# Block scores and value products over the later halves' columns only

**Profiler page.** How to read it: one execution, slowest core, us unless ns; L and a number is a source line. 1 busy time by engine, 2 the same in 40 slices (tenths; PEclk the granted TensorE clock), 3 DMA queues, 4 the chain that set the end, 5 groups by cost and what they waited for, 6 DMA issues and landing times.

```text
span 1767.0 us, 23227 instructions
## 1 busy us (share of the span) xinstructions
PE 1704.7 (96%) x9594; PEld 1484.4 (84%) x9594; DVE 1291.5 (73%) x1119; ACT 1039.1 (59%) x942; POOL 98.3 (6%) x85
## 2 busy tenths in 40 slices
PE   8999889999999999789999999999999999899997
PEld 7988778999999978678888888888888888788886
DVE  6636755444357347649988888888888888888897
ACT  4443333333334344257777777777777777777776
POOL 2001120000000011203200000000000000000200
PEclk9997989999999989899999999999999999999999
DMA  9549263443553513259999999999999999899994
GB/s 298 167 149 276 57 180 109 160 141 102 146 168 123 164 39 85 60 179 341 392 394 396 397 366 388 367 387 394 363 386 377 366 398 386 312 394 365 381 393 186
DMA packets 272616, 474.07 MB, mean 268 GB/s; under 512 B 41578, under 2 KB 103266, under 8 KB 272504
## 3 DMA queue, kind: packets, MB, share of 16 engines
q1 hardware_dynamic: 266432, 452.37, 71.9%
q10 hardware_dynamic: 3368, 12.75, 2.2%
q0 software_dynamic: 2704, 7.39, 1.5%
HBM read 454.69 MB, written 29.84 MB: 274 GB/s over the span
## 4 chain that ended last, share of the span: by engine, by line
PE 92%; DVE 5%; ACT 1%; issue 1%; DMA 0%; ACTq 0%; DVEq 0%
PE ps L1712 17%; PE ps L1713 17%; PE ps L2355 12%; PE ps L1707 9%; PE ps L1708 9%; PE ps L2376 6%; PE ps L1806 4%; PE ps L2241 3%; PE ps L1923 2%; PE ps L2259 1%; PE ps L2394 1%; PE ps L1901 1%; PE ps L2203 1%; DVE spL L1592 1%; PE ps L1883 1%
## 5 line engine op out<-in xcount | busy, mean ns | idle before, releaser
L1592 DVE TENSOR_TENSOR spL<-ring,spH 128x2048 fp32r<-128x2048 f32 x336 | 767.3, 2292 | 99.2 <-ACT spH L967 96.5
L967 ACT ACTIVATE spH<-ring 128x2048 fp32r<-128x2048 f32 x336 | 643.0, 1916 | 130.7 <-PE ps L2355 68.1
L1712 PE MATMUL ps<-spH,XH 128*128 128x512 f32 x896 | 353.7, 395 | 1.8 <-issue 1.8
L1713 PE MATMUL ps<-spH,XL 128*128 128x512 f32 x896 | 349.4, 390 | 0.0
L1050 DVE TENSOR_TENSOR spL<-ring,spH 128x2048 fp32r<-128x2048 f32 (+1 forms) x74 | 158.8, 2146 | 182.3 <-ACT spH L662 182.2
L1707 PE MATMUL ps<-hnH,spH 128*128 128x320 f32 x928 | 277.4, 313 | 4.0 <-DVE hnL L1065 2.2
L1708 PE MATMUL ps<-hnL,spH 128*128 128x320 f32 x928 | 275.7, 311 | 0.0
L662 ACT ACTIVATE spH<-ring 128x2048 fp32r<-128x2048 f32 (+1 forms) x74 | 133.4, 1803 | 187.7 <-PE ps L2241 73.6
L2355 PE MATMUL ps<-spL,XH 128*128 128x512 f32 x896 | 240.9, 390 | 2.3 <-issue 1.8
L2355 PEld LDWEIGHTS ps<-spL,XH 128*128 128x128 f32 x896 | 168.0, 188 | 39.0 <-issue 2.2
L1712 PEld LDWEIGHTS ps<-spH,XH 128*128 128x128 f32 x896 | 168.3, 188 | 35.9 <-issue 2.2
(11 more groups left out here) (365 smaller groups left out, 1797.3 us busy)
## 6 DMA issues: line engine op xcount, KB each, us to landing
ring<-in_w_exp_in_dram SPq DMA_DIRECT2D x224, 1024.0 KB, 8.3
ring<-in_w_exp_out_dram SPq DMA_DIRECT2D x112, 1024.0 KB, 7.9
ring<-in_w_in_dram SPq DMA_DIRECT2D x28, 1024.0 KB, 5.3
ring<-in_w_ffn_in_dram SPq DMA_DIRECT2D x22, 1024.0 KB, 5.1
token_rows<-token_rows ACTq DMA_DIRECT2D x1, 11776.0 KB, 40.6
ring<-in_w_ffn_out_dram SPq DMA_DIRECT2D x16, 704.0 KB, 4.6
ring<-in_w_out_dram SPq DMA_DIRECT2D x8, 1024.0 KB, 5.0
out_dram<-ring SPq DMA_DIRECT2D x32, 256.0 KB, 2.7
```

The costliest lines, as they stand in the source:

```text
L967: A(esplit(j)[0], src, ACT.Copy).then_inc(S("hi_done"), 1)
L1592: V.tensor_tensor(lo, eslot(j)[0], hi.bitcast(F32), ALU.subtract).then_inc(S("split_done"), 1)
L1712: mm(out, x[0], w, start=start, stop=False)
L1713: return mm(out, x[1], w, start=False, stop=False)
```

**Timings so far.**

- median of 3 runs: 1766.98 us (1762.48 to 1768.28)
- the profiled execution: 1768.81 us, its span 1767.0 us
- PE, busy: 1704.7 us, 96%
- PEld, busy: 1484.4 us, 84%
- DVE, busy: 1291.5 us, 73%
- ACT, busy: 1039.1 us, 59%
- chain that ended last: PE 92%, DVE 5%

**Task.**

```python
def hgrn2_chunked(q, k, v, logf, s0):
    # S_t = diag(f_t) S_{t-1} + k_t v_t^T ; o_t = S_t^T q_t
    def step(s, inp):
        qb, kb, vb, gb = inp
        G = jnp.cumsum(gb, axis=1)
        o_inter = jnp.einsum('bthk,bhkv->bthv', qb * jnp.exp(G), s)
        diff = G[:, :, None] - G[:, None, :]
        decay = jnp.exp(jnp.where(causal, diff, -jnp.inf))
        scores = jnp.einsum('bthk,btshk->btsh', qb, decay * kb[:, None])
        o_intra = jnp.einsum('btsh,bshv->bthv', scores, vb)
        ...
        return s_new, o_inter + o_intra
```

**Modification.** Level v's scores are computed, masked and multiplied with the values only for the columns (queries) in the later half of each pair of blocks, packed: n/2 columns a level in place of n. The mask row of a prompt head goes from 768 to 448 columns, that of a sample head from 256 to 160, so the scores of a head fit into one PSUM bank. Heads take banks 2 and 3 in turn, and scores wait for the mask of two heads before. The value product begins with the full-width diagonal part; the levels are added to every other block of columns of the output. The count of matmuls stays.

```diff
         "id": np.eye(P), "ones": np.ones((P, P)),
-        "mask": np.concatenate([mp[:, :LOW], mp[:, LOW:].sum(1, keepdims=True)], 1).reshape(P, -1), "ms": ms.reshape(NS, -1), "seq": seq, "turn": turn,
+        "mask": np.concatenate([mp[:, v, (i >> v) % 2 == 1] for v in range(LOW)] + [mp[:, LOW:].sum(1)], 1),
+        "ms": np.concatenate([ms[:, v, (i[:NS] >> v) % 2 == 1] for v in range(LS)] + [ms[:, LS]], 1),
+        "seq": seq, "turn": turn,
...
-                    SCv = flat(SCb[h % 2])[:, 0:((LOW if t < 2 else nl) + 1) * n]
-                    if t < 2:
-                        V.tensor_tensor(SCv, ps[:, 2:4, :].rearrange("p b n -> p (b n)")[:, 0:(LOW + 1) * n], tabv("mask"),
-                                        ALU.mult).then_inc(S("sc_done"), 1)
-                    else:
-                        V.tensor_tensor(SCv[0:n], ps[0:n, 2, 0:(nl + 1) * n], tabv("ms")[0:n], ALU.mult
-                                        ).then_inc(S("sc_done"), 1)
+                    w = (LOW if t < 2 else LS) * n // 2 + n
+                    V.tensor_tensor(flat(SCb[h % 2])[0:n, 0:w], ps[0:n, 2 + h % 2, 0:w],
+                                    tabv("mask" if t < 2 else "ms")[0:n], ALU.mult).then_inc(S("sc_done"), 1)
...
+                def later(x, v):
+
+                    return x.rearrange("p (g r b) -> p g r b", r=2, b=1 << v)[:, :, 1]
...
-                    if j:
-
-                        pe.wait_ge(S("sc_done"), j)
-                    full = LOW if t < 2 else nl
-                    for v in range(full + 1):
-                        at_ = (v * n) % 512
-                        out = ps[0:n, 2 + (v * n) // 512, at_:at_ + n]
-                        if v < full:
-                            m = mm(out, flat(Ykb[h % 2])[:, v * n:(v + 1) * n],
-                                   flat(Yqb[h % 2])[:, v * n:(v + 1) * n], start=True, stop=True)
-                        else:
-                            m = mm(out, kT[:, h, o:o + n], qT[:, h, o:o + n], start=True, stop=True)
+                    if j >= 2:
+
+                        pe.wait_ge(S("sc_done"), j - 1)
+                    full, bank = LOW if t < 2 else nl, 2 + h % 2
+                    for v in range(full):
+                        m = mm(ps[0:n, bank, v * n // 2:(v + 1) * n // 2].rearrange("p (g b) -> p g b", b=1 << v),
+                               flat(Ykb[h % 2])[:, v * n:(v + 1) * n],
+                               later(flat(Yqb[h % 2])[:, v * n:(v + 1) * n], v), start=True, stop=True)
+                    at_ = full * n // 2
+                    m = mm(ps[0:n, bank, at_:at_ + n], kT[:, h, o:o + n], qT[:, h, o:o + n], start=True, stop=True)
...
-                    for v in range(top + 1):
-                        m = mm(out, vtk_of(t)[0:n, h * P:(h + 1) * P], flat(SCb[h % 2])[0:n, v * n:(v + 1) * n],
-                               start=v == 0, stop=v == top and t != 1)
+                    vh, sc = vtk_of(t)[0:n, h * P:(h + 1) * P], flat(SCb[h % 2])[0:n]
+                    mm(out, vh, sc[:, top * n // 2:top * n // 2 + n], start=True, stop=False)
+                    for v in range(top):
+                        m = mm(later(out, v), vh, sc[:, v * n // 2:(v + 1) * n // 2].rearrange("p (g b) -> p g b", b=1 << v),
+                               start=False, stop=v == top - 1 and t != 1)
```

More of the change, by code:

```diff
@@ L1907, in scores @@
                         for s0 in range(0, n, 2 * b):
-                            m = mm(ps[s0:s0 + b, 2 + (full * n) // 512, at_ + s0 + b:at_ + s0 + 2 * b],
+                            m = mm(ps[s0:s0 + b, bank, at_ + s0 + b:at_ + s0 + 2 * b],
                                    flat(Ykb[h % 2])[:, v * n + s0:v * n + s0 + b],
```

**Predicted.** Where the change acts, TensorE was taken to set the pace, with VectorE's mask mostly waiting. Terms of +3.8 us for short records and -4 us from VectorE summed to 0 us, giving 1766 us, range 1752 to 1783 us.

**After the run.** Run time went up by 0.57%.

The changed kernel takes 1776.01 us, against 1767.07 us before, measured beside one another: a ratio of 1.0057, with a 95% interval of 1.0042 to 1.0071. It is slower, by about 9 us between the medians. One of its six executions took 2142 us at a granted clock of 0.74; it counts in the median (1775.6 us without it) and not in the ratio.

The account below looks back on a forecast made before the run.

Parts of the forecast that it names:

- the likeliest case: Whole kernel: time within 0.3% of the kernel before, chance 0.42, against 0.28 for faster and 0.30 for slower.
- the sum: Scan stage: +3.8 us for short records, -4 us from less waiting for the mask, 0 us for the two banks; total 0 us.
- Half the columns buy no time: TensorE's score and value records: 64 columns no cheaper than 128, since the weight load sets the pace and all loads stay.
- The short form's extra price: Prompt heads' score and value records: about 12 ns more each at full clock, over 20 records, 8 heads, 2 layers: +3.8 us.
- VectorE's gain: Scan's mask: 340 ns less per prompt head, about 100 per sample head; five or six waits a layer give back -4 us.
- The clock, the way to slower that was named: Scan: thinner streams delay the clock's rise some ten microseconds a layer or lower it between heads; kernel near 1780 us; slower 0.30.
- the 0 for the scan: Scan stage: predicted net change of 0 us, from +3.8 us for short records and -4 us of TensorE's waiting.

**Why the prediction was wrong.**

The forecast was 1766 us, no change; the time is 1776.0 us. It lies inside the stated range of 1752 to 1783 us, but the likeliest case was missed.

**The main cause of the loss: a smaller table moved tiles in SBUF.** The change drops 416 columns of the mask tables, so tiles behind them stand 1664 bytes lower. In the experts, which hold no line of the change, every third unit (a streamed block of expert weights) is streamed from a third pair of buffers, spH2 and spL2. This pair no longer stands at the same remainder modulo 256 bytes as the weight tile that TensorE loads meanwhile. The up units on it (up and down are the two products of an expert) go from 227.1 to 232.9 ns a record, some down units slow by as much, and the experts go from 956.8 to 963.9 us. With 1664 empty bytes put behind the table, and the change otherwise whole, the kernel took 1765.94 us beside 1765.78 for the old one (ratio 1.0011, 0.9999 to 1.0023), and the experts 956.5. With the computation of before, and empty bytes alone moving these tiles and one ring buffer, ring6, it took 1771.55 us beside 1765.78 (ratio 1.0038, 1.0015 to 1.006) and the experts 964.0; ring6 moved alone cost nothing (ratio 0.9989, 0.9973 to 1.0006). This is shown from both sides.

**The step that failed: the sum had only terms of the stage that the change names.** It came to 0 for the scan and was then taken for the kernel. The line of the diff that shrinks the table was read as a smaller mask only; that the tiles behind it shift, and what that does to the experts' 957 us, was not asked. The missing term is +7.1 us of the 8.9 between the medians.

**Half the columns buy no time: held.** It was argued that a record of 64 columns against a 128-wide weight costs what one of 128 columns does, since the weight load sets the pace. At full clock ten score records took 1.12 us before and after, and at the same granted clock of 0.87 TensorE was busy for 76.8 us of a layer's scan with either width. At the low clock ten score records went from 2.13 to 2.03 us, a twentieth. The Trainium skill ("TensorE: Matmul & The Clock Gate", section "LDWEIGHTS (loading the stationary operand)") has the load go by the weight's columns, whatever its rows. The traces agree: with 128 weight columns at the low clock a record took 205 ns (1.23/6) with 64 rows and 32 streamed columns, and 203 ns (2.03/10) with 128 rows and 64 streamed columns.

**The short form's extra price: mis-sized.** 12 ns more for each record, +3.8 us, came from dividing a group of eight that held a wait for the mask (1.90 us, 237 ns each) by its count. The value records of half width became 6 ns cheaper (112 to 106) and the score records stayed equal.

**VectorE's gain: held, and hidden by the clock.** The mask shrank by 332 ns where 340 were forecast. (VectorE's work in all was put at 7.0 us; by the forecast's own figures it is 16 x 0.34 + 8 x 0.1 = 6.2 us, which did not enter the sum.) The sum had 4 us given back. In two executions whose granted clock over layer 0's scan was the same, 0.87, the old scan took 80.5 us and the changed one 78.9, with TensorE's idle time down from 3.7 to 2.1 us. That is 1.6 us a layer, or 3.2 us if both layers gain as much. What of this the second PSUM bank brought was not separated from the shorter mask.

**The clock, the way to slower that was named: real, but small, and not the cause of the loss.** It was feared that thinner streams delay the rise of the clock by some ten microseconds a layer. In layer 1 the mean granted clock over the scan was 0.87 in all four profiled executions with the changed scan and 0.89 to 0.93 in all six with the old one. In layer 0 it scatters widely, and the profiled pair's 0.81 against 0.83 is within that scatter: the old computation itself, with only ring6 and the third pair of buffers in other places, had 0.80 from 125 to 150 us, where the kernel before had 0.54:

```profile
125.00:150.00 25.00, 22.61 (x158) 17.44 (x158) 14.21 (x29) 9.99 (x16) 7.26 (x6) 0.80 0.97 317
```

Over whole executions on one chip the mean granted clock was 0.9765 in the 24 with the changed scan and 0.9787 in the 27 with the old one. Times 1766 us that is about 4 us, an estimate from these clocks, and about what the shorter scan gives back. This fits that the kernel with the tiles in their old places is level with the old one. Which part of the change holds the clock down, the thinner streams or something else, was not varied.

**So the 0 for the scan came out partly by luck.** It was 3.8 us too much for short records against 4 us from VectorE; what was measured is no extra price for short records, about 3 us gained from less waiting, and about as much lost to the clock.

**What stays open.** With the third pair of buffers alone put back at its old remainder under the change, the experts took 958.3 us, 1.8 us more than with all tiles back (956.5). Down units whose weights lie in hTH, which the smaller table also shifts, went from about 229 to 234.3 ns a record, which fits, but hTH was not moved by itself. Of the 8.9 us between the medians 1.8 are not the experts'; they were not assigned to a stage.

**What to carry to other kernels.**

A change that makes a table or tile smaller moves everything allocated behind it; before its time is judged, the offsets of the tiles in the hottest loop belong in the comparison, and a run with the freed bytes left empty separates the two. In a loop bound by TensorE like this one (float32r, 128 x 128 weights, 512 streamed columns), the records came fastest when the weight tile and the streamed tile started at the same remainder modulo 256 bytes; it is worth trying. Going from 128 to 64 streamed columns saved next to nothing where a 128-wide weight is loaded for each short stream. And where the granted clock differs between two traces, a stage is best compared between executions with the same clock in it: here that brought out a gain of 1.6 us a layer that the profiled pair hid.

**What the runs showed of the hardware.**

With float32r tiles, 128 x 128 weights and 512 streamed columns at a granted clock of 1.00, the spacing of records depends on the distance between the start of the weight tile and that of the streamed tile, modulo 256 bytes (medians over the experts' units, turns with transposes in front left out; each is taken over the seven gaps between a unit's eight records, from starts given to 10 ns, so it is good to about 1.4 ns):

| weight tile minus streamed tile, modulo 256 | ns a record | seen in |
|---|---|---|
| 0 | 227.1 (225.7 to 227.1) | up units of the old kernel; also with all tiles 128 bytes higher |
| 192 | 228.6 to 229.3 | down units with hTH before; up units with XH moved by 192 |
| 128 | 231.4 to 232.9 | up units on spH2 after; up units with XH moved by 128 |
| 64 | 231.4 to 234.3 | down units with hTH on the first pairs after, and on all with the pair alone put back |

hTH and hTH1 are the weight tiles of the down units, XH that of the up units, and spH2 is the third buffer for streamed data. A longer move (192 bytes) costs less than a shorter one (128): the kernel of before with XH and XL moved by 192 bytes took 1769.5 us, with 128 it took 1778.4, beside 1766.8 with neither. That the remainder is one of 256, and that the distance counts and not the place, rests on two runs: under the change, spH2 and spL2 moved up by 256 bytes left the experts at 963.4 us (963.9 without the move), and in the old kernel all tiles moved up by 128 bytes left them at 956.7 (956.8). Only these four distances were seen. The Trainium skill ("TensorE: Matmul & The Clock Gate", section "Step-by-step: what each phase is for") has the engine read streamed data and weights through two independent ports, so that loading the next weights takes no bandwidth from the running matmul. Here the spacing of records did depend, by 1.5 to 7 ns, on where the weight tile and the streamed tile stand to each other; the measurement decides. By what they hinder one another was not found.
